# A decoder layer on eight cores: filler products, an early power, the order of the first transfers and of the first products

### What does this kernel compute?

```python
mod = jax.nn.silu(c) @ w_ada[l] + b_ada[l]                # c is (1, 1024), w_ada is (1024, 9216)
sh1, sc1, gt1, sh2, sc2, gt2, sh3, sc3, gt3 = jnp.split(mod, 9, axis=-1)
u = modulate(h, g_ffn1[l], sh1, sc1)                      # rms_norm(h, g) * (1 + scale) + shift
h = h + FFN_RES * gt1[:, None, :] * swiglu(u, w1_gate[l], w1_up[l], w1_down[l])
u = modulate(h, g_mix[l], sh2, sc2)
y = hybrid_mixer(u, w_in[l], ...)
h = h + gt2[:, None, :] * y
u = modulate(h, g_ffn2[l], sh3, sc3)
h = h + FFN_RES * gt3[:, None, :] * swiglu(u, w2_gate[l], w2_up[l], w2_down[l])
return rms_norm(h, g_final)                               # x is (1, 512, 1024), the hidden width is 2816
```

### What does the change do?

Nine edits, all in the opening. `c_row` is asked for by ScalarE, so that SyncE begins with x; `vec` is asked for by ScalarE after the two silus. GpSimd raises one constant to a power before the mean is there. VectorE does `ada(0)` ahead of the mean. Eleven more filler products stand between the first twelve and the small products, behind the second, fourth and sixth addition of squares, and one more follows the spread. In the first seven of the eight steps the three terms of the split are the outer loop, and each term has its own waits.

```diff
-WARM = (12, 5, 5)
+WARM = (12, 5, 6)
+WARM_STEPS = {2: 4, 4: 4, 6: 3}
...
-                sp.dma_start(k.c_row[:, :], a.c).then_inc(s_c, 16)
                 for part in range(DT // X_TILES):
...
                 pool.wait_ge(s_ones, 3)
+                G.tensor_tensor(k.warm_power[:, :], k.ones[:, :], k.minus_half[:, 0:1], ALU.pow)
                 norm_power(k, pool, k.mean[:, :], k.rstd[:, :], s_chain1, 1, s_rstd1)
...
+                act.dma_start(k.c_row[:, :], a.c).then_inc(s_c, 16)
                 act.dma_start(k.idF[:, :], a.ident).then_inc(s_idf, 16)
-                act.dma_start(k.vec[:, :], a.vec).then_inc(s_vec, 16)
                 for h in range(2):
                     act.wait_ge(s_c_spread, h + 1)
                     A.activation(k.cbc[:, h * HALF:(h + 1) * HALF], bank[h][:, :], ACT.Silu).then_inc(s_csil, 1)
+                act.dma_start(k.vec[:, :], a.vec).then_inc(s_vec, 16)
...
+                dve.wait_ge(s_csil, 2)
+                ada(0)
                 dve.wait_ge(s_ss1, 1)
                 norm_mean(k, bank_ss1[:, 0:QT], k.mean[:, :], s_chain1)
-                dve.wait_ge(s_csil, 2)
-                ada(0)
                 ada(1)
...
                 keep_busy(WARM[0])
+                for added, n in WARM_STEPS.items():
+                    pe.wait_ge(s_sum1, added)
+                    keep_busy(n)
                 pe.wait_ge(s_sum1, DT - 1)
...
-                for kt in range(DT):
+                for kt in range(DT - 1):
+                    _, hi, lo = (x[:, kt % SLICES] for x in k.first)
+                    for j in range(3):
+                        if j == 0:
+                            pe.wait_ge(s_slice_hi, kt + 1)
+                            pe.wait_ge(s_uh1, kt + 1)
+                        elif j == 1:
+                            pe.wait_ge(s_slice_lo, kt + 1)
+                        else:
+                            pe.wait_ge(s_ul1, kt + 1)
+                        for f in range(FIRST):
+                            if kt == 0 and j == 0 and f == 2:
+                                pe.wait_ge(s_rms1, 1)
+                            for part in range(2):
+                                w, x = split_terms(hi[:, f, part], lo[:, f, part], k.uh[:, kt], k.ul[:, kt])[j]
+                                mm = M(gu_bank(f // 2, f % 2, part)[:, :], w, x, start=(kt == 0 and j == 0), stop=False)
+                    mm.then_inc(s_step, 1)
+                for kt in (DT - 1,):
                     pe.wait_ge(s_slice_lo, kt + 1)
                     pe.wait_ge(s_ul1, kt + 1)
-                    if kt == 0:
-                        pe.wait_ge(s_rms1, 1)
```

More of the change, by code:

```diff
@@ L166, in allocate @@
     k.warm = at("table_warmer", [P, 1], F32, 49.6875)
+    k.warm_power = at("power_warmer", [P, 1], F32, 49.71875)
     k.nmax = at("minus_max", [P, 4, PAIRS], F32, 49.75)
@@ L1268, in _ @@
                                                                    k.ul[:, kt])):
[L1269 to L1273, removed]
+                                mm = M(out, w, x, start=False, stop=(j == 2))
+                            mm.then_inc((s_gate, s_up)[part][f % 2], 1)
                 for g in range(2, GROUPS):
```

### What did one profiled run look like?

One profiled execution on the slowest core, in us unless ns is written; L12 is line 12 of the kernel. 1 busy time (PEld: TensorE's weight loads), 2 busy tenths in 40 slices (PEclk: granted clock), 3 DMA queues, 4 the chain that ended last, 5 costly groups with the idle time before them and its releaser, 6 DMA issues.

```text
span 608.8 us, 6812 instructions; the slowest of 8 cores (580.0 to 608.8 us)
## 1 busy us (share of the span) xinstructions
PE 575.6 (95%) x2780; PEld 429.0 (70%) x2780; DVE 328.7 (54%) x529; ACT 178.9 (29%) x276; POOL 22.9 (4%) x30
## 2 busy tenths in 40 slices
PE   5799999999999999999999999999999999799875
PEld 4788888888888878878788888899787543233232
DVE  2798792687656576675766677575614621200001
ACT  4232631112122222222222253337415770110001
POOL 0100000000000000000000000152200000100001
PEclk9788888888889999999999999999999999799987
DMA  8999629535494877728291723333499999999991
GB/s 240 331 331 326 229 86 297 214 84 192 170 298 134 264 223 231 251 100 265 90 325 69 277 69 129 147 139 140 132 312 336 339 339 342 335 326 342 340 361 37
DMA packets 28433, 139.90 MB, mean 230 GB/s; under 512 B 4337, under 2 KB 4721, under 8 KB 18418
## 3 DMA queue, kind: packets, MB, share of 16 engines
q1 hardware_dynamic: 28114, 139.35, 68.9%
q10 hardware_dynamic: 288, 0.12, 0.1%
HBM read 139.19 MB, written 0.26 MB: 229 GB/s over the span
## 4 chain that ended last, share of the span: by engine, by line
PE 76%; DMA 12%; DVE 5%; ACT 4%; issue 2%; POOL 0%; SPq 0%; POOLq 0%; DVEq 0%; ACTq 0%
PE bank L1192 29%; PE bank L1211 15%; PE bank L1335 11%; PE bank L1269 8%; DMA stream_slot<-in_stream 5%; DMA f_raw_gu<-in_gu 5%; PE bank L1300 4%; PE bank L1328 2%; PE bank L1229 2%; DMA hT<-in_xT 2%; ACT f_hi_gu L353 1%; PE bank L1440 1%; DVE minus_max L1087 1%; DVE h_own L1147 1%; PE bank L1409 0%
## 5 line engine op out<-in xcount | busy, mean ns | idle before, releaser
L1192 PE MATMUL bank<-u_hi,f_lo_gu 128*128 128x512 f32 x288 | 116.3, 404 | 0.0
L1192 PE MATMUL bank<-u_lo,f_hi_gu 128*128 128x512 f32 x288 | 116.2, 404 | 0.0
L1192 PE MATMUL bank<-u_hi,f_hi_gu 128*128 128x512 f32 x288 | 116.2, 404 | 0.0
L906 DVE SCALAR_TENSOR_TENSOR hT<-bank,gate,hT 128x512 f32<-128x512 f32 x80 | 57.8, 748 | 31.3 <-PE bank L1211 31.3
L1335 PE MATMUL bank<-stream_slot,u_own 128*64 128x512 f32 (+1 forms) x288 | 64.9, 598 | 6.1 <-DMA stream_slot<-in_stream 5.1
L1192 PEld LDWEIGHTS bank<-u_lo,f_hi_gu 128*128 128x128 f32 x288 | 57.0, 198 | 11.8
L1192 PEld LDWEIGHTS bank<-u_hi,f_hi_gu 128*128 128x128 f32 x288 | 57.0, 198 | 11.8
L1192 PEld LDWEIGHTS bank<-u_hi,f_lo_gu 128*128 128x128 f32 x288 | 57.0, 198 | 11.6
L1211 PE MATMUL bank<-f_hid_hi,f_hi_dn 128*128 128x512 f32 x144 | 57.9, 402 | 2.4 <-DVE hT L906 2.3
L1211 PE MATMUL bank<-f_hid_hi,f_lo_dn 128*128 128x512 f32 x144 | 57.5, 399 | 0.0
L1211 PE MATMUL bank<-f_hid_lo,f_hi_dn 128*128 128x512 f32 x144 | 57.4, 399 | 0.0
(11 more groups left out here) (225 smaller groups left out, 787.9 us busy)
## 6 DMA issues: line engine op xcount, KB each, us to landing
stream_slot<-in_stream SPq DMA_DIRECT2D x57, 1024.0 KB, 16.7
ada_ring<-in_w_ada SPq DMA_DIRECT2D x36, 512.0 KB, 11.8
ada_extra<-in_w_ada SPq DMA_DIRECT2D x36, 512.0 KB, 13.0
f_raw_gu<-in_gu SPq DMA_DIRECT2D x18, 1024.0 KB, 8.2
f_raw_dn<-in_dn SPq DMA_DIRECT2D x18, 512.0 KB, 5.7
f_raw_first<-in_gu_first SPq DMA_DIRECT2D x8, 512.0 KB, 17.4
hT<-in_xT SPq DMA_DIRECT2D x4, 512.0 KB, 9.9
k_w_raw<-in_wk SPq DMA_DIRECT2D x1, 1536.0 KB, 12.7
```

The lines of the kernel that those rows point to most:

```text
L906: V.scalar_tensor_tensor(k.hT[:, m], bank[4 + m % 4][:, :], k.gate[:, 0, m:m + 1], k.hT[:, m], ALU.mult, ALU.add).then_inc(s_bank, 1)
L1192: mm = M(out, w, x, start=(kt == 0 and j == 0), stop=(kt == DT - 1 and j == 2))
```

### What were the times without the change?

| | |
|---|---|
| measured time, median of 3 runs | 611.79 us (610.64 to 612.82) |
| span of the profiled execution (core 1, the slowest) | 608.8 us |
| spans of cores 0 to 7 | 602.0, 608.8, 591.3, 584.9, 586.9, 580.0, 586.2, 581.5 us |
| TensorE busy on core 1 | 575.6 us (95%) |
| x lands in full on core 1 | at 12.86 us |
| ten passes of filler on core 1 | 2.48 us from 18.41, 1.28 us from 22.18 |
| granted clock on core 1 | 1.00 from 5 to 14 us, 0.50 from 16 to 21, 1.00 from 22 to 26, 0.81 from 30 to 150 |
| granted clock on core 2, 30 to 150 us | 1.00 |
| chain that ended last, core 1, 565.80 to 597.18 us | a wait for the stream of weights, 31.24 us |

### Faster or slower?

Run time stayed within half a per cent, down by 0.42%.

The changed kernel took 609.89 us (median of 6 executions) beside 612.31 us of the kernel before (6 executions). The ratio is 0.9958 with a 95% interval of 0.9941 to 0.9975: a gain of 2.4 us by the medians. On another chip (the third of this document), beside 20 executions of the kernel before, it took 610.5 against 613.56 us, a ratio of 0.9917 (0.9887 to 0.9948). In some executions one die lost far more of its clock and took over 640 us (660.0 in one of the six after): they count in the medians, but not in the ratios or the ranges.

The account below looks back on a forecast made before the run. The slowest core was taken as bound by TensorE from its first steady product, behind a serial chain whose shortened links sum to -3.8 us. Forecast 607.9 us, between 604.5 and 610.8 in 8 of 10 cases.

Parts of the forecast that it names:

- an earlier first product moves the end by as much: Core 1, bound by TensorE from 25.26 to 210 us: an earlier first steady product moves the whole rest forward equally.
- The power ahead of time: First power in the opening: 1.88 us before, against a median of 0.71 for the five; -1.2 us.
- x first: Start of the opening: SyncE no longer issues c first, which took 0.34 us; about -0.4 us.
- The clock of the small products: Small products of the opening: 1.86 us at clock 0.50, some 0.95 with idle time filled; -0.9 us.
- of the spread: Spread in the opening, 1.51 us before and mostly at the low clock; -0.6 us.
- The mean behind one modulation tile: Mean in the opening waits for one modulation tile, 1.23 us, that starts with the small products; +0.3 us.
- the second tile: Second modulation tile and its small steps in the opening end about when the spread does; +0.2 us.
- The weaker rival: First modulation tile lands after the additions end, holds up the mean, leaves 2 us of gain; no chance given.
- The first product from u_hi alone: First steady product needs only u_hi, ready at 23.96 us, not the low parts; started at 25.26; -1.2 us.
- VectorE feeds TensorE in time: Behind the first steady product: VectorE, 5.2 us a step, keeps ahead of TensorE, 6.3 at 0.81.
- The rival, more cores at 0.81 for longer: Cores 0 and 1: 0.81 stretch some 50 us longer, about 9 us less the 3.8, 617 us; slower chance 0.08.

### Why the prediction came near, and which terms of it missed

The forecast was 607.9 us, 3.8 us less than 611.79, for one reason: on the cores at 0.81, which set the time, TensorE is busy without a gap from its first steady product on, so an earlier first product moves the end by as much. It measured 609.89 against 612.31 us, 2.4 us less.

- **Main cause, as forecast in kind.** The first steady product starts 2.5 us earlier on the mean of the eight cores (22.36 instead of 24.85 us), and the cores at 0.81 keep it: 49.8 and 49.9 us from there to the end of the eight steps before, 49.2 to 49.6 after. Over the whole kernel, on a second chip, the cores with one stretch at 0.81 took 0.8 us less than those of the kernel before where only the new order of the products was taken back (first steady product 1.3 us earlier), 2.9 us less where only the order of the small transfers was (3.3 us earlier), and 1.9 us more where twenty more fillers stood ahead of the products (1.8 us later; two cores only). With a standard error of 0.5 to 0.8 us on each mean that fits one to one. It holds for these cores alone: on cores at 1.00 there, a head start of 1.3 to 3.3 us brought 0.1 to 1.1.
- **The power ahead of time (forecast -1.2 us): the step that failed.** The slow one of five powers was taken for a first one. It is slow because VectorE's `ada` instruction, which reads two operands from SBUF, started just before it. With that instruction moved behind it and no earlier power at all, it took 1.02 us on all eight cores; with both beside each other and `ada` first it took 1.88 to 2.02 us, warmed or not. The other powers of the kernel have two columns or one, not four, and take 0.71 and 0.54 us. The Trainium skill, "SBUF — State Buffer", section "Who interferes with whom", says that a VectorE instruction with two inputs in SBUF contends with a GpSimd instruction that reads SBUF, and that the one issued first blocks the other. The trace agrees for the power: 1.93 us when `ada(1)` came first and 1.02 when it came second. The other way round it does not: `ada(1)`, started 0.22 us into a power, took its usual 1.23 us.
- **x first (forecast -0.4): it came out at +0.2.** The additions ended 1.3 us earlier (0.8 by the run with the old order of transfers), more than the 0.34 us of the saved request, but the identity, now asked for behind c and beside x, landed at 8 to 10 us instead of by 6.3. The fillers need it, so all 23 of them ran in one block past the last addition, and the small products began at 16.10 us instead of 15.90. With the old order of the small transfers and everything else as changed they began at 15.37.
- **The clock of the small products (forecast -0.9) and of the spread (-0.6): right in size.** 1.87 us became 0.95, at a granted clock of 1.00 instead of 0.50, and the spread up to the first y 2.0 became 1.35, though on one core of eight the spread was still at 0.50. Part of it is luck. Without the eleven added fillers the small products still took 1.05 us at full clock, because the late identity had pushed the first twelve up to 14 us; only the spread was then slow, on four cores. With the identity early again and the eleven fillers in, both were fast on all eight cores.
- **The mean behind one modulation tile (forecast +0.3) and the second tile (+0.2): nothing.** The tile was done before the small products were, which the fillers had held up, and y started 0.12 us after the spread ended. The weaker rival, a modulation tile that lands late and holds up the mean, did not occur here for the same reason. Without the eleven fillers, when the small products came earlier, it did on four cores, by up to 0.7 us.
- **The first product from u_hi alone (forecast -1.2): right.** From y to the first product it was 2.80 us and is 1.69; undone alone, it came 1.2 us later. That VectorE feeds TensorE in time held at 0.81; a core at 1.00 waited 3.0 us between 30 and 72 us.
- **The rival, more cores at 0.81 for longer: not seen as an effect of the change.** In the first pair of profiles two cores before and all eight after were at 0.81, which looks like it. But the stretch is as long: from 29 to 188 us on core 1 before, from 30 to 192 on core 0 after. And on a chip where nearly all cores are at 0.81, they are with either kernel.
- **Not in the forecast: a second stretch at 0.81 near the end.** In the profile after, cores 0 to 3 have it from 531 to 536 us on, and it costs them some 4 us against cores 4 to 7; where it begins before 530 us, on the third chip, some 8. On that chip the cores with a like number of such stretches are 1.1 to 2.1 us faster with the change, and the rest of the 3.1 us between the medians goes with fewer long second stretches. On the first chip only one execution of the kernel before has clocks core by core, so how much of its 2.4 us is the earlier start cannot be told; that it is so near the 2.5 us of the start is in part luck.

The terms as they came out: +0.2 for the start of the small products, -0.9 for them, 0 for the power, -0.65 for the spread, -1.1 for the order of the terms, together -2.5 us.

### What carries over to other kernels?

Filler work has inputs of its own: when the small transfer that feeds it is moved back in the queue, the filler starts late, runs into the work it was to bridge, and gives back part of what the clock gains (here the first steady product came 0.8 us later than with the identity in front). A slow instance of an instruction is not a first-use cost until something else is excluded: look at what the neighbour engine started just before it. And where cores run at different clocks, ask what the slowest of them is bound by, since a head start that a full-clock core loses waiting for operands is kept by a core at a lower clock. Before two times are compared, sort the cores by their clock: here a second stretch at 0.81 near the end cost 4 to 8 us, more than the whole change gained.

### What was not expected of the hardware?

- The long stretch at 0.81 comes in pairs of cores (0 and 1, 2 and 3, and so on), 4 to 9 us after the first steady product, and in every one of these cores the clock is 1.00 again by 195 us, though TensorE stays as busy. Some pairs have a second one from 500 to 540 us on. On the second chip, executions with at least one pair at 0.81 for the first stretch alone took 603.5 to 609.0 us, those with none 588.6 to 591.9. The Trainium skill, "TensorE: Matmul & The Clock Gate", section "Seeing it yourself", states a peak-current limiter that takes a whole die to 13/16 of the clock and holds it while the load lasts. The size agrees (0.81 granted). The rest does not, here: in the profile before, cores 0 and 1 are at 0.81 from 30 to 150 us and cores 2 and 3 at 1.00, and core 1 is back at 1.00 at 189 us with TensorE busy all the time from 150 to 210.
- The two cores of such a pair differed by 3 to 7 us in span in three profiles, at the same clock and with starts less than 1 us apart: 602.0 and 608.8 us before (cores 0 and 1), 598.5 and 604.8 with the terms innermost (cores 3 and 2), 598.6 and 602.1 with the old order of transfers (cores 6 and 7). In the profile before, core 1 waits three times some 10 us of the chain for a tile of weights between 210 and 288 us, and core 0 not at all. In the one after core 0 waits (twice, 209 to 254 us), and core 1 does not. In both it is the core that started later.
- On chips of the same kind the kernel before took 608.4 and 613.56 us, a spread larger than the effect that was studied: comparisons hold only on the same chip.
